# One fused decoder layer on eight cores: first norm with one activation a tile, turns by contraction chunk, and first loads in halves

### What is the reference?

```python
x = layer_norm(ALPHA * x + 0.5 * swiglu(x, wg1, wu1, wd1), g0, b0)     # FFN, hidden 2816
mix = token_mix(x, ...)          # mLSTM and stick-breaking attention, gates from one projection
x = layer_norm(ALPHA * x + mix, g1, b1)
x = layer_norm(ALPHA * x + 0.5 * swiglu(x, wg2, wu2, wd2), g2, b2)
x = layer_norm(ALPHA * x + sigmoid(x @ w_pg + b_pg) * (p @ w_ple), g3, b3)

def layer_norm(x, g, b):
    mu, var = mean(x), mean((x - mu) ** 2)        # over the features
    return (x - mu) * rsqrt(var + 1e-5) * g + b
```

### What was edited?

Start: the four weight loads and the first x loads are issued in halves, in order of use, one part of them from the other queue; token half 0 of the first products goes by x half (two contraction chunks) over four weight quarters, then the next. Norm: VectorE evacuates all 16 outputs and takes statistics between them; ScalarE computes `(x - mean) * rstd` with one activation a tile (`scale=rstd`, `bias=-mean*rstd`); the gain is multiplied on VectorE (tiles 2, 3, 6, 7) and GpSimd (0, 1, 4, 5). The offset is a per-partition bias in the evacuation of the transposed banks, and `X` itself gets it later on GpSimd. A transposed bank holds one feature chunk of four tiles, no longer four chunks of one tile. `v_tensor` is called in pieces between the transposes. `POOL_LO` loses one entry, whose low part goes to VectorE.

```diff
@@ -289,7 +290,7 @@
                                  (SEG, 0, 3 * OPC)]]
 
 
-        POOL_LO = [O_MIX + 1, O_PG]
+        POOL_LO = [O_PG]
 
         def slot_of(n):
             if n < O_O:
@@ -480,8 +481,8 @@
         def xt_in(a, t, q):
             return sem(f"x_or_slot_in{2 * (2 * t + a) + q}"), 16
 
-        def load_xt(eng, a, t):
-            for q in range(2):
+        def load_xt(eng, a, t, qs=range(2)):
+            for q in qs:
                 k, c = slice(4 * a + 2 * q, 4 * a + 2 * q + 2), slice(HALF * t, HALF * t + HALF)
                 eng.dma_start(X[:, k, c], x_t[k, :, c].rearrange("k p n -> p k n")).then_inc(xt_in(a, t, q)[0], 16)
 
@@ -497,16 +498,31 @@
                 sp.wait_ge(sem("f_split"), at(g, A22 if f else A12) + 1)
             sp.dma_start(fraw(s)[f], w_ffn_in[6 * (s // 2) + 2 * (s % 2) + f]).then_inc(fraw_in(s, f)[0], 16)
 
+        def load_first(sp, n):
+
+            s, f, a = FIRST[n]
+            c = slice(HALF * a, HALF * a + HALF)
+            sp.dma_start(fraw(s)[f][:, c], w_ffn_in[2 * s + f][:, c]).then_inc(first_in(n)[0], 16)
+
+        def first_in(n):
+
+            s, f, a = FIRST[n]
+            return (sem("first_in"), 64) if a else fraw_in(s, f)
+
         def load_down(sp, i, f):
             if i or f:
                 sp.wait_ge(sem("fd_lo"), 2 * i + f)
             sp.dma_start(DRAW, w_ffn_in[6 * i + 4 + f]).then_inc(sem("fd_in"), 16)
 
         def start_sync(sp):
-            load_raw(sp, 0, 0)
-            load_raw(sp, 1, 0)
-            load_raw(sp, 0, 1)
-            load_raw(sp, 1, 1)
+            for n in range(3):
+                load_first(sp, n)
+            load_xt(sp, 0, 0, [1])
+            load_first(sp, 3)
+            load_xt(sp, 1, 0, [0])
+            for n in range(4, 8):
+                load_first(sp, n)
+            load_xt(sp, 1, 0, [1])
             load_xt(sp, 0, 1)
             load_xt(sp, 1, 1)
 
@@ -526,7 +542,7 @@
 
         def first_hi(act, n):
             s, f, a = FIRST[n]
-            act.wait_ge(*fraw_in(s, f))
+            act.wait_ge(*first_in(n))
             nc.scalar.copy(first_part(n)[0], quads(s)[2 * f + a]).then_inc(sem("f_hi"), 1)
 
         def first_lo(pool, n):
@@ -580,20 +596,17 @@
             nc.scalar.copy(BH[j][:, TWO[q], :], src[:, TWO[q], :]).then_inc(sem("b_hi"), 1)
 
         def start_scalar(act):
-            load_xt(act, 0, 0)
-            load_xt(act, 1, 0)
+            load_xt(act, 0, 0, [0])
             first_hi(act, 0)
             b_hi(act, A11, 0)
-            b_hi(act, A11, 1)
             first_hi(act, 1)
             first_hi(act, 2)
+            b_hi(act, A11, 1)
             first_hi(act, 3)
             b_hi(act, A12, 0)
-            first_hi(act, 4)
+            for n in range(4, 8):
+                first_hi(act, n)
             b_hi(act, A12, 1)
-            first_hi(act, 5)
-            first_hi(act, 6)
-            first_hi(act, 7)
             b_hi(act, X01, 0)
             b_hi(act, X01, 1)
             b_hi(act, S4, 0)
@@ -900,24 +913,29 @@
                         last = three(down_ps(o), HH[:, f, h, t], HL[:, f, h, t], wh[:, c], wl[:, c], f == 0, f == 1)
                     last.then_inc(sem("f_down_done"), 1)
 
-            def first(n, t):
+            def first(n, t, q):
 
                 w, f, a = FIRST[n]
-                if t == 0:
+                if t == 0 and q == 0:
                     pe.wait_ge(sem("f_split"), n + 1)
                 j = {v: b for b, v in B_AT.items()}[a, t]
                 wh, wl = first_part(n)
                 bank = PS[BANK_0[t][w, f]]
-                for k in range(4):
-                    if n % 4 == 0 and k % 2 == 0:
-                        pe.wait_ge(sem("b_lo"), 2 * B_ORDER.index(j) + k // 2 + 1)
+                if n % 4 == 0:
+                    pe.wait_ge(sem("b_lo"), 2 * B_ORDER.index(j) + q + 1)
+                for k in range(2 * q, 2 * q + 2):
                     c = slice(k * P, k * P + P)
                     last = three(bank, wh[:, c], wl[:, c], BH[j][:, k, :], BL[j][:, k, :], a == 0 and k == 0, a == 1 and k == 3)
-                last.then_inc(sem("f_mm" if t else "f_first_or_own_ax"), 1)
-
-            for t in range(2):
-                for n in range(len(FIRST)):
-                    first(n, t)
+                if q:
+                    last.then_inc(sem("f_mm" if t else "f_first_or_own_ax"), 1)
+
+            for a in range(2):
+                for q in range(2):
+                    for n in range(4 * a, 4 * a + 4):
+                        first(n, 0, q)
+            for n in range(len(FIRST)):
+                first(n, 1, 0)
+                first(n, 1, 1)
             for i in range(1, FI):
                 g, u = 2 * i, 2 * i + 1
                 product(g, A11, A12)
@@ -978,14 +996,30 @@
                 hidden(dve, i, 2)
             last_part(FI - 1)
             i = FI - 1
-            for h in range(2):
-                for tl in range(4):
-                    evac(i, 8 * h + 2 * tl)
-                    evac(i, 8 * h + 2 * tl + 1)
-                    if tl:
-                        evac_hook(4 * h + tl - 1, 16 * i + 8 * h + 2 * tl)
-                evac_hook(4 * h + 3, 16 * i + 8 * h + 8)
-                half_hook(h)
+            for tt in range(TT):
+                evac(i, 2 * tt)
+                if tt == TT - 1:
+                    ln_gain(dve, 2)
+                    ln_gain(dve, 3)
+                evac(i, 2 * tt + 1)
+                if 1 <= tt <= 4:
+                    ln_stats(dve, tt - 1)
+                if tt == 4:
+                    ln_variance(dve, 0)
+                if tt == 5:
+                    ln_inverse(dve, 0)
+            t_lo(dve, range(2))
+            ln_stats(dve, 4)
+            ln_stats(dve, 5)
+            t_lo(dve, range(2, 4))
+            ln_stats(dve, 6)
+            ln_stats(dve, 7)
+            ln_variance(dve, 1)
+            t_lo(dve, range(4, 6))
+            ln_inverse(dve, 1)
+            t_lo(dve, range(6, 8))
+            ln_gain(dve, 6)
+            ln_gain(dve, 7)
 
         def ln_loads(sp):
 
@@ -993,57 +1027,63 @@
             sp.dma_start(lng_t, ln_g[0].partition_broadcast(P)).then_inc(sem("ln_gb_in"), 16)
             sp.dma_start(lnb_t, ln_b[0].partition_broadcast(P)).then_inc(sem("ln_gb_in"), 16)
 
-        def ln_stats(dve, tt, count):
-            dve.wait_ge(sem("f_down_evac"), count)
+        def ln_stats(dve, tt):
+            dve.wait_ge(sem("f_down_evac"), 16 * (FI - 1) + 2 * tt + 2)
             for h in range(2):
                 nc.vector.bn_stats(stats[:, tt, 6 * h:6 * h + 6], X[:, tt, HALF * h:HALF * h + HALF])\
                     .then_inc(sem("ln_st"), 1)
             dve.wait_ge(sem("ln_st"), 2 * tt + 2)
             nc.vector.bn_aggr(mv[:, tt, :], stats[:, tt, :]).then_inc(sem("ln_mv"), 1)
 
-
-
-        def ln_centre(dve, h):
+        def ln_variance(dve, h):
             t4 = slice(4 * h, 4 * h + 4)
             dve.wait_ge(sem("ln_mv"), 4 * h + 4)
             nc.vector.tensor_scalar(ve[:, t4], mv[:, t4, 1], EPS / ALPHA ** 2, None, ALU.add).then_inc(sem("ln_ve"), 1)
-            dve.wait_ge(sem("ln_gb_in"), 32)
-            for tt in range(4 * h, 4 * h + 4):
-                nc.vector.scalar_tensor_tensor(out=X[:, tt, :], in0=X[:, tt, :], scalar=mv[:, tt, 0:1], in1=lng_t,
-                                               op0=ALU.subtract, op1=ALU.mult).then_inc(sem("ln_ctr"), 1)
-                if tt == 4 * h:
-                    dve.wait_ge(sem("ln_sd"), h + 1)
-                    nc.vector.reciprocal(rstd[:, t4], ve[:, t4]).then_inc(sem("ln_rstd"), 1)
-            dve.wait_ge(sem("ln_rstd"), h + 1)
-            for tt in range(4 * h + 2, 4 * h + 4):
-                dve.wait_ge(sem("ln_ctr"), tt + 1)
-                nc.vector.scalar_tensor_tensor(out=X[:, tt, :], in0=X[:, tt, :], scalar=rstd[:, tt:tt + 1], in1=lnb_t,
-                                               op0=ALU.mult, op1=ALU.add).then_inc(sem("ln_y_v"), 1)
-
-        def ln_scale(act, h):
+
+        def ln_root(act, h):
             t4 = slice(4 * h, 4 * h + 4)
             act.wait_ge(sem("ln_ve"), h + 1)
             nc.scalar.sqrt(ve[:, t4], ve[:, t4]).then_inc(sem("ln_sd"), 1)
-            act.wait_ge(sem("ln_rstd"), h + 1)
-            for tt in range(4 * h, 4 * h + 2):
-                act.wait_ge(sem("ln_ctr"), tt + 1)
-                nc.scalar.mul(X[:, tt, :], X[:, tt, :], rstd[:, tt:tt + 1]).then_inc(sem("ln_n"), 1)
+
+        def ln_inverse(dve, h):
+
+            t4 = slice(4 * h, 4 * h + 4)
+            dve.wait_ge(sem("ln_sd"), h + 1)
+            nc.vector.reciprocal(rstd[:, t4], ve[:, t4]).then_inc(sem("ln_rstd"), 1)
+            dve.wait_ge(sem("ln_rstd"), 2 * h + 1)
+            nc.vector.scalar_tensor_tensor(out=shift[:, t4], in0=mv[:, t4, 0], scalar=-1.0, in1=rstd[:, t4],
+                                           op0=ALU.mult, op1=ALU.mult).then_inc(sem("ln_rstd"), 1)
+
+        def ln_normal(act, tt):
+
```

(133 more changed lines are left out.)

### What did one profiled run look like?

How to read it: one execution, slowest core, us unless ns; L and a number is a source line. 1 busy time by engine, 2 the same in 40 slices (tenths; PEclk the granted TensorE clock), 3 DMA queues, 4 the chain that set the end, 5 groups by cost and what they waited for, 6 DMA issues and landing times.

```text
span 1314.3 us, 14211 instructions; the slowest of 8 cores (1286.1 to 1314.3 us)
## 1 busy us (share of the span) xinstructions
PE 1263.2 (96%) x5709; PEld 1047.5 (80%) x5709; DVE 731.2 (56%) x786; ACT 467.8 (36%) x616; POOL 446.5 (34%) x283
## 2 busy tenths in 40 slices
PE   6999999999999999999969999999999999999996
PEld 4888888888888888888757888988878878768885
DVE  4744453536354444536288249851165564888857
ACT  4424232232323232322313244510133443746653
POOL 4446272644545362735335113401133122100001
PEclk9999999999999999999988887889999999988887
DMA  7311120111111120211122112005144453779990
GB/s 241 145 65 56 41 80 33 65 48 48 48 65 49 48 81 17 80 49 49 35 62 64 51 50 81 32 1 160 64 134 159 176 192 129 262 260 333 344 320 16
DMA packets 31637, 139.10 MB, mean 106 GB/s; under 512 B 4038, under 2 KB 4422, under 8 KB 24404
## 3 DMA queue, kind: packets, MB, share of 16 engines
q1 hardware_dynamic: 29444, 131.82, 29.9%
q10 hardware_dynamic: 2128, 6.38, 1.5%
HBM read 137.61 MB, written 0.52 MB: 105 GB/s over the span
## 4 chain that ended last, share of the span: by engine, by line
PE 88%; DVE 6%; DMA 3%; POOL 1%; issue 1%; ACT 1%; DVEq 0%; ACTq 0%
PE banks L387 14%; PE banks L389 14%; PE banks L388 14%; PE banks L876 10%; PE banks L878 10%; PE banks L877 10%; PE banks L381 6%; PE banks L383 3%; PE banks L1407 2%; POOL segments L224 1%; DMA raw<-in_w_split 1%; DVE x_transposed L358 1%; PE banks L1415 1%; DMA x_and_later<-in_x_t 1%; PE banks L1636 1%
## 5 line engine op out<-in xcount | busy, mean ns | idle before, releaser
L224 POOL TENSOR_TENSOR segments<-raw,segments 128x1024 fp32r<-128x1024 f32 x32 | 81.9, 2566 | 269.8 <-ACT segments L219 269.8
L946 DVE SCALAR_TENSOR_TENSOR x_and_later<-banks,x_and_later 128x512 f32<-128x512 f32 x176 | 120.2, 688 | 89.6 <-PE banks L389 89.4
L557 POOL TENSOR_TENSOR segments<-sums,segments 128x512 fp32r<-128x512 f32 x80 | 111.7, 1400 | 115.6 <-ACT segments L550 115.6
L387 PE MATMUL banks<-mixer_parts 128*128 128x512 f32 x352 | 138.2, 393 | 11.3 <-DVE x_and_later L946 10.4
L388 PE MATMUL banks<-mixer_parts 128*128 128x512 f32 x352 | 137.8, 391 | 0.0
L389 PE MATMUL banks<-mixer_parts 128*128 128x512 f32 x352 | 137.7, 391 | 0.0
L876 PE MATMUL banks<-x_transposed,segments 128*128 128x512 f32 x320 | 124.5, 389 | 0.0
L877 PE MATMUL banks<-x_transposed,segments 128*128 128x512 f32 x320 | 124.5, 389 | 0.0
L878 PE MATMUL banks<-x_transposed,segments 128*128 128x512 f32 x320 | 124.5, 389 | 0.0
L387 PE MATMUL banks<-x_transposed,segments 128*128 128x512 f32 (+1 forms) x256 | 103.3, 404 | 14.7 <-DVE x_transposed L635 12.8
L570 POOL TENSOR_TENSOR mixer_parts<-mixer,mixer_parts 128x1024 fp32r<-128x1024 f32 x22 | 56.2, 2556 | 167.4 <-ACT mixer_parts L566 167.4
(11 more groups left out here) (263 smaller groups left out, 2647.9 us busy)
## 6 DMA issues: line engine op xcount, KB each, us to landing
mixer<-in_w_own SPq DMA_DIRECT2D x36, 1024.0 KB, 11.8
raw<-in_w_split SPq DMA_DIRECT2D x57, 512.0 KB, 3.9
raw<-in_w_ffn SPq DMA_DIRECT2D x42, 512.0 KB, 3.7
mixer<-in_w_ffn SPq DMA_DIRECT2D x24, 512.0 KB, 4.9
own_weights<-in_w_own SPq DMA_DIRECT2D x12, 1024.0 KB, 11.9
raw<-in_w_own SPq DMA_DIRECT2D x6, 1024.0 KB, 10.6
x_and_later<-in_x_nat ACTq DMA_DIRECT2D x2, 2048.0 KB, 8.9
x_and_later<-in_x_t ACTq DMA_DIRECT2D x4, 512.0 KB, 13.8
```

The lines of the kernel that those rows point to most:

```text
L224: nc.gpsimd.tensor_tensor(lo, raw[n % 2], hi, ALU.subtract).then_inc(w_split, 1)
L387: nc.tensor.matmul(ps, lh, rh, start=start, stop=False)
L557: nc.gpsimd.tensor_tensor(lo, src, hi, ALU.subtract).then_inc(sem("f_split"), 1)
L946: nc.vector.scalar_tensor_tensor(out=xs, in0=down_ps(o), scalar=0.5 / ALPHA, in1=xs, op0=ALU.mult, op1=ALU.add).then_inc(sem("f_down_evac" ...
```

### How long did it take before?

| what | us |
|---|---|
| device time, median of 3 runs | 1306.4 |
| the profiled execution's own time | 1316.01 |
| its span on the slowest core (core 2) | 1314.3 |
| spans of the 8 cores | 1286.1 to 1314.3 |
| busy: TensorE, VectorE, ScalarE, GpSimd | 1263.2, 731.2, 467.8, 446.5 |
| TensorE's largest single waits in it | 10.4, 3.5, 2.8, 2.5 |

### What was expected?

TensorE, busy 96% of the span, was taken as the bound; 4 from the start plus 12 from the norm minus 1 for offsets made 15 to 16 us, so 1290.5 us, 8 times in 10 between 1280 and 1301.

### Faster or slower?

Run time went down by 0.79%.

The change makes the kernel faster: 1295.41 us median over 20 runs, against 1305.47 for the kernel before. The ratio is 0.9921 with a 95% interval of 0.9893 to 0.9949: 10 us, between 7 and 14.

A forecast was written before the change was run, and what follows sets the result against it.

The forecast's parts named there:

- The start: At the kernel's start, half loads by chunk start TensorE about 1 us earlier, skip a 2.4 us wait, reach fast clock sooner: about 4 us.
- The norm: Around the first norm, early bank evacuation removes waits of 10.4 and 2.5 us and 2 of slow restart, less 3: 12 us.
- less 3: At the first norm, TensorE newly stands 3 us for half 0: its variance, a ScalarE pass per tile, two GpSimd gain passes.
- The low part: Near the end, moving one low part to VectorE is worth nothing that can be seen.
- The loss behind the norm: After the norm, eight GpSimd offset passes, four more than before, hold up low parts of gate weights: may cost 1 us.
- The clock: After the restart, the 50 us at 0.81 may go without the pause, raising the gain, or last longer; no separate chance.

### Why was the prediction right in its range, and which terms were off?

The forecast was a gain of 15 to 16 us: 4 from the start, 12 from the norm, 1 lost to later passes, nothing from the one low part. Measured were 10 us of device time (ratio 0.9921, 0.9893 to 0.9949), and 12 us on cores at full clock. The time lies in the range, but in part by luck: the norm gave about half of its 12 us, and the low part, counted as nothing, gave 5.

- **The main cause of the gain** is three stretches in which TensorE no longer stands, of about equal size at full clock: the start 4 to 5 us, the norm 5 to 6 us, the low part 5 us. Each was run by itself. The start alone moved the beginning of the last down product from 660.7 to 656.3 us; the norm alone took the median core span at full clock from 1291.2 to 1285.6 us; the low part alone from 1291.2 to 1286.1.
- **The start, forecast 4 us: as measured.** The forecast was a first matmul about 1 us earlier, no wait of 2.4 us for the second half of x, and fast matmuls some microseconds sooner. Over the eight cores the first matmul went from 10.4 to 9.4 us in the median, the wait is gone on all of them, and the first fast matmuls went from 17.8 to 14.5. The 21.0 us that the forecast read for these was the latest of the eight cores; four had them by 16.1.
- **The norm, forecast 12 us: the mechanism right, the size wrong.** The evacuations come first, as forecast, and the 10.4 and 2.5 us waits are gone. The term that failed is "less 3" for new standing. There are two new waits, 4.1 and 3.15 us on a core at full clock, 7.3 in place of 3. Both have to do with GpSimd. It begins the offset of half 0 just when VectorE multiplies the gain of tiles 6 and 7, and those two passes take 6.5 us; with GpSimd's offset held until they were done they took 2.4 us, and the wait was gone (at clock 0.81, where it had been 1.2). Ahead of the first wait two such passes take 4.55 us beside GpSimd's own gain passes, so by estimate about 2 us of the 4.1 can be put down to that; no run took it away. A slow restart comes on top. Behind the first wait the 16 transposes take 3.28 us on core 0, where 1.97 is their time at full clock. Behind the second wait core 0 has 1.97, but core 1 has 3.67 and then matmuls of 0.63 to 0.77 us in place of 0.39, its lower level of 1.2 GHz. Over 700 to 740 us core 0 shows a clock of 1.00 and needs 82.3 us from the beginning of the last down product to the last evacuation of the value projection; cores 1 and 2 show 0.91 and need 85.4 and 85.1. Before needs 89.1 to 89.7. So at full clock the norm gave 4 to 7 us of the 12; on cores at 0.81 behind it, 7 to 9.
- **The low part, forecast as worth nothing that can be seen: wrong.** Put on VectorE alone, in the kernel before, it gave 5.1 to 5.8 us at equal clock; given back to GpSimd in the whole change, it cost 4.9 to 5.6. The forecast put this term at nothing without a reason. What the pass cost was its neighbour: beside GpSimd's 6.3 us subtraction, VectorE's 0.69 us add of two SBUF operands took 4.32, with TensorE waiting 3.5 us for it and then, on six of eight cores, working slowly for some microseconds. The stretch around the merge is 5.6 us without this and 10.8 in the median with it, which accounts for the 5 us. The wait of 3.5 us was in the profile of the kernel before; its releaser was not followed one step further, to what stretched it.
- **The loss behind the norm, forecast 1 us from GpSimd's offset passes: of that size where it can be read.** The offsets do hold something up, by way of a queue: SyncE issues the next weight loads only behind the last offset, ScalarE waits for these weights and evacuates the gates' banks 0.8 to 2.6 us later than before, counted from the value projection, and TensorE's wait for the gate chain's last scan grows from 1.8 us to 2.3 to 4.2. This is read from the traces of both kernels; no run took the evacuation out from behind those loads. The rest of the account does not close: the three single gains sum to 15 to 16 us at full clock, and the whole change has 12.3, so 3 to 4 us are taken back, more than this wait. The spans come from two chips and some medians from few cores, so how much of that is real stays open.
- **The clock, named as the main uncertainty: it stayed one, and did not settle to either side.** The forecast was that without the 10 us pause the stretch at 0.81 might go, or last longer. Cores have it or not in both kernels, and the share of cores without it differs as much between the kernel before on one chip and on another (22 of 120 core spans, then 52 of 80) as between kernels. What it costs a core has changed, from 9 us (1290.9 to 1300.3) to under 5 (1278.6 to 1283.2); one part of this is the wait before the transposes of half 1, which is 1.2 us at 0.81 and 3.1 at full clock. Why only some cores fall stays open.

### What carries over to other kernels?

Price a pass on GpSimd by what runs on VectorE beside it, not by GpSimd's idle time: here an add of two SBUF operands on VectorE stood until GpSimd's pass was done. Where TensorE waits for a VectorE operation, compare the duration of that one with the same line elsewhere in the trace; here it was 4.32 against 0.69 us. Where a queue waits for a result before one load, ask which loads stand behind it: here the weights of a later stage waited for the norm's last offset. For changes of under 1%, compare core spans at equal granted clock and the time of one milestone, since the slowest of eight cores can hide 4 us.

### What did the runs show of the hardware that was not expected?

In these traces a GpSimd pass does not slow a VectorE pass over two SBUF operands by a share, it holds it: 0.69 us became 4.32, ending 0.55 us behind the GpSimd pass, while a pass with one operand in a bank kept its 0.68 us. GpSimd is held as well: four offset passes took 11.4 us beside VectorE's two gain passes, and 9.4 where VectorE had only passes with an operand in a bank beside them.
